# DeltaNet chunk chain handled by pairs of heads, cached values summed on TensorE, and constant matmuls in the first stages

**Profiler page.** One profiled execution on the slowest core, in us unless ns is written; L12 is line 12 of the kernel. 1 busy time (PEld: TensorE's weight loads), 2 busy tenths in 40 slices (PEclk: granted clock), 3 DMA queues, 4 the chain that ended last, 5 costly groups with the idle time before them and its releaser, 6 DMA issues.

```text
span 587.4 us, 8561 instructions; the slowest of 8 cores (577.5 to 587.4 us)
## 1 busy us (share of the span) xinstructions
PE 504.7 (86%) x3610; PEld 478.5 (81%) x3610; DVE 231.4 (39%) x462; ACT 184.6 (31%) x268; POOL 117.4 (20%) x88
## 2 busy tenths in 40 slices
PE   0145988798989899999999999999629999999995
PEld 0025987798889899797989898988629999999995
DVE  0499297544536942325541022386403200000002
ACT  2384423677634447421313123112102120000003
POOL 2062421111150003611111022623460000000000
PEclk9997999699999989899999999599858999999999
DMA  4920211022232972511006019336997999993001
GB/s 135 223 80 0 73 37 36 2 71 57 66 95 88 318 235 82 140 37 37 2 0 162 21 42 313 95 92 203 316 258 251 320 339 336 320 356 148 1 1 37
DMA packets 59758, 79.67 MB, mean 136 GB/s; under 512 B 15788, under 2 KB 44608, under 8 KB 59720
## 3 DMA queue, kind: packets, MB, share of 16 engines
q1 hardware_dynamic: 51368, 71.50, 40.0%
q0 software_dynamic: 1536, 4.21, 2.5%
q10 hardware_dynamic: 6816, 3.41, 1.9%
HBM read 70.15 MB, written 8.97 MB: 135 GB/s over the span
## 4 chain that ended last, share of the span: by engine, by line
PE 61%; DVE 19%; issue 7%; ACT 7%; DMA 5%; SPq 0%; DVEq 0%; ACTq 0%
PE PS L1618 10%; PE PS L1623 10%; PE PS L1456 6%; PE PS L1457 6%; PE PS L1461 6%; DVE acc L1000 4%; DMA x_all<-xT 4%; DVE x_all L934 3%; PE PS L1551 2%; PE PS L1526 2%; PE PS L1536 2%; PE PS L1355 1%; DVE acc L999 1%; PE PS L1354 1%; PE PS L1515 1%
## 5 line engine op out<-in xcount | busy, mean ns | idle before, releaser
L1456 PE MATMUL PS<-act_hi,hi_a 128*128 128x342 f32 x384 | 127.2, 335 | 0.8 <-ACT hi_a L686 0.8
L1457 PE MATMUL PS<-act_lo,hi_a 128*128 128x342 f32 x384 | 123.3, 325 | 0.0
L401 POOL TENSOR_TENSOR lo_a<-raw_a,hi_a 128x1024 fp32r<-128x1024 f32 x16 | 42.4, 2651 | 213.1 <-ACT hi_a L686 213.1
L1456 PEld LDWEIGHTS PS<-act_hi,hi_a 128*128 128x128 f32 x384 | 74.3, 193 | 2.0 <-issue 1.9
L1457 PEld LDWEIGHTS PS<-act_lo,hi_a 128*128 128x128 f32 x384 | 74.5, 194 | 1.0 <-issue 1.0
L1461 PE MATMUL PS<-act_hi,lo_a 128*128 128x342 f32 x384 | 68.7, 321 | 0.0
L1461 PEld LDWEIGHTS PS<-act_hi,lo_a 128*128 128x128 f32 x384 | 62.5, 190 | 0.0
L1618 PE MATMUL PS<-a_t,raw_c 128*128 128x130 f32 x512 | 59.1, 275 | 0.0
L1623 PE MATMUL PS<-u_t,raw_c 128*128 128x130 f32 x512 | 58.8, 275 | 0.0
L1618 PEld LDWEIGHTS PS<-a_t,raw_c 128*128 128x128 f32 x512 | 58.2, 191 | 0.0
L1623 PEld LDWEIGHTS PS<-u_t,raw_c 128*128 128x128 f32 x512 | 58.0, 191 | 0.0
(11 more groups left out here) (291 smaller groups left out, 787.0 us busy)
## 6 DMA issues: line engine op xcount, KB each, us to landing
raw_c<-wup SPq DMA_DIRECT2D x32, 512.0 KB, 11.8
raw_c<-wdn SPq DMA_DIRECT2D x32, 512.0 KB, 10.9
raw_a<-win SPq DMA_DIRECT2D x23, 512.0 KB, 4.9
x_all<-xT SPq DMA_DIRECT2D x3, 1368.0 KB, 21.4
wo_t<-wo SPq DMA_DIRECT2D x8, 512.0 KB, 12.8
spare_a<-win SPq DMA_DIRECT2D x6, 512.0 KB, 7.1
kn_d<-nat SPq DMA_DIRECT2D x4, 512.0 KB, 3.4
kn_g<-kn_d SPq DMA_DIRECT2D x8, 256.0 KB, 4.8
```

The lines of the kernel that those rows point to most:

```text
L401: eng.tensor_tensor(lo, raw, hi.bitcast(F32), ALU.subtract).then_inc(w_lo_done, 1)
L1456: pe.matmul(out, hi[:, k, 0:m], act_hi[:, k, cs], start=(k == 0), stop=False)
L1457: pe.matmul(out, hi[:, k, 0:m], act_lo[:, k, cs], start=False, stop=False)
```

**Timings so far.**

| what | value |
|---|---|
| time, median of 3 runs | 589.76 us (588.41 to 592.13) |
| the profiled execution's own time | 589.16 us |
| its span, slowest core (core 3) | 587.4 us |
| spans of the 8 cores | 577.5 to 587.4 us |
| mean granted TensorE clock of the cores | 0.945 to 0.952 |
| TensorE matmul busy | 504.7 us (86%) |
| VectorE, ScalarE, GpSimd busy | 231.4, 184.6, 117.4 us |

**Reference program.**

```python
def fox_attend(q, k, v, dq, dk, q_pos, k_pos):
    '''Softmax attention with forgetting bias D[t]-D[s]; q (B,Q,H,D), k/v (B,K,H,D), dq (B,Q,H), dk (B,K,H).'''
    s = jnp.einsum('bqhd,bkhd->bhqk', q, k).astype(jnp.float32) * (HD_A ** -0.5)
    bias = jnp.swapaxes(dq, 1, 2)[:, :, :, None] - jnp.swapaxes(dk, 1, 2)[:, :, None, :]
    causal = k_pos[None, :] <= q_pos[:, None]
    s = jnp.where(causal, s + bias, -jnp.inf)
    p = jax.nn.softmax(s, axis=-1)
    return jnp.einsum('bhqk,bkhd->bqhd', p.astype(v.dtype), v)

def gdn_chunked(q, k, v, g, beta, s0):

...
    decay = jnp.exp(jnp.where(incl, gc[..., :, None] - gc[..., None, :], -jnp.inf))
    kk = jnp.einsum('bhnid,bhnjd->bhnij', k, k)
    a = jnp.eye(C, dtype=jnp.float32) + jnp.where(strict, bt[..., :, None] * kk * decay, 0.0)
    rhs = jnp.concatenate([v * bt[..., None], k * (bt * jnp.exp(gc))[..., None]], axis=-1)
    sol = lax.linalg.triangular_solve(a, rhs, left_side=True, lower=True, unit_diagonal=True)
    u, w = sol[..., :DV_B], sol[..., DV_B:]
    qk = jnp.where(incl, jnp.einsum('bhnid,bhnjd->bhnij', q, k) * decay, 0.0)
    qg = q * jnp.exp(gc)[..., None]
    kg = k * jnp.exp(gc[..., -1:] - gc)[..., None]
    gl = jnp.exp(gc[..., -1])

    def step(S, xs):
        u_n, w_n, qk_n, qg_n, kg_n, gl_n = xs
        v_new = u_n - jnp.einsum('bhcd,bhde->bhce', w_n, S)
        o = jnp.einsum('bhcd,bhde->bhce', qg_n, S) + jnp.einsum('bhcs,bhse->bhce', qk_n, v_new)
        S = S * gl_n[..., None, None] + jnp.einsum('bhcd,bhce->bhde', kg_n, v_new)
        return S, o

    xs = tuple(jnp.moveaxis(t, 2, 0) for t in (u, w, qk, qg, kg, gl))
    s_fin, o = lax.scan(step, s0, xs)
    o = jnp.moveaxis(o, 0, 2)
    return jnp.moveaxis(o, 1, 3).reshape(B, L, H_B, DV_B), s_fin

def sample_layer(x, ck, cv, clf, page_table, conv_state, ssm_state,
...
    k_all = jnp.concatenate([ck[page_table].reshape(DB, P, H_A, HD_A).astype(k.dtype), k], axis=1)
    v_all = jnp.concatenate([cv[page_table].reshape(DB, P, H_A, HD_A).astype(v.dtype), v], axis=1)
    lf_all = jnp.concatenate([clf[page_table].reshape(DB, P, H_A).astype(jnp.float32), lf], axis=1)
    d_all = jnp.cumsum(lf_all, axis=1)
    q_pos = P + jnp.arange(T, dtype=jnp.int32)
    k_pos = jnp.arange(P + T, dtype=jnp.int32)
    fo = fox_attend(q, k_all, v_all, d_all[:, P:], d_all, q_pos, k_pos)
```

**Modification.** The chain works in two pairs of heads: each link signals after two heads, in banks 4 and 5, one for each pair. The value pages get buffers of their own, GpSimd issues one value gather after each product of a key page, and the weighting and adding of value pages leave GpSimd: `spv` is 32 matmuls (4 heads, 8 pages) with the probabilities as the moving operand, and moves from pass 4, stage 2 to pass 3, stage 4. In pass 0 each of the six stages ends in three 128x128 matmuls of `ident` and `ones` into bank 4, which nothing reads. The output projection's tiles are laid out over five stages of the last pass, loads of chunks 2 and 3 wait for later signals, and the first MLP loads wait for `spv`.

```diff
@@ -78,7 +78,7 @@
     (0, 0): ("av", 3), (0, 1): ("pv", 3), (0, 2): ("ot", 0), (0, 3): ("qb", 0), (0, 4): ("dec7", 0),
     (1, 0): ("bias", 0), (1, 1): ("pred", 0), (1, 2): ("outer", 0), (1, 3): ("qk7", 0), (1, 4): ("so", 0),
     (2, 2): ("mxt", 0), (2, 3): ("mall", 0), (2, 5): ("psum", 0),
-    (4, 2): ("spv", 0),
+    (3, 4): ("spv", 0),
...
@@ -275,7 +275,10 @@
         at += 5 * 2048
         OT = place("OT", [P, H, NO], at)
         OQ = place("OQ", [P, H, NO], at + 2080)
-        assert at + 4160 <= RING_A
+        at += 4160
+        value_at = [at + 2048 * i for i in range(5)] + [RING_A + 16384 + 2048 * i for i in range(3)]
+        assert at + 5 * 2048 <= RING_A
+        v_page = [place(f"v_page{j}", [P, MIX], a) for j, a in enumerate(value_at)]
...
+        def half(f, q):
+
+            return PS[:, 4 + f, 256 * q:256 * q + 256].rearrange("p (h d) -> p h d", h=2)
...
                 if c >= 4:
-                    sp.wait_ge(s_made, c - 3)
+                    sp.wait_ge(s_made, 2 * (c - 3))
...
-            sp.wait_ge(y5_ready, 1)
+            sp.wait_ge(x5_ready, 1)
             load_chunk(2)
             load_triangles(4)
-            sp.wait_ge(x5_ready, 1)
+            sp.wait_ge(x6_ready, 1)
             load_chunk(3)
             load_triangles(5)
...
-            sp.wait_ge(prod_ready, 1)
+            sp.wait_ge(prod_ready, 2)
             sp.wait_ge(x6_ready, NT)
+            sp.wait_ge(aux_taken, taken(("spv", 0)))
...
-            def gather_pages(src, s):
-
-                for j in range(NPG):
-                    if j >= 2:
-                        pool.wait_ge(s[j % 2], 16 * (j // 2))
-                    gather(pages, src, j, s[j % 2])
-                for i in range(2):
-                    pool.wait_ge(s[i], 16 * NPG // 2)
+            def gather_page(dst, src, j, s):
+
+                if j >= 2:
+                    pool.wait_ge(s[j % 2], 16 * (j // 2))
+                gather(dst, src, j, s[j % 2])
...
-            def cached_values(j0, j1):
-
-                for j in range(j0, j1):
-                    last = pool.tensor_tensor(pages[:, j, :].rearrange("p (h d) -> p h d", h=H), pages[:, j, :].rearrange("p (h d) -> p h d", h=H),
-                                              per_head(pp[:, j, :]), ALU.mult)
-                last.then_inc(pv_made, 1)
-
-            gather_pages(cache_k, kpage_in)
+            for j in range(NPG):
+                gather_page(pages[:, j, :], cache_k, j, kpage_in)
             pool.wait_ge(aux_taken, taken(("qb", 0)))
             for j in range(NPG):
+                pool.wait_ge(kpage_in[j % 2], 16 * (j // 2 + 1))
                 last = pool.tensor_tensor(pages[:, j, :], pages[:, j, :], qb[:, :], ALU.mult)
-            last.then_inc(prod_ready, 1)
-            pool.wait_ge(score_ready, 2)
-            gather_pages(cache_v, vpage_in)
-            pool.wait_ge(sp_ready, 1)
-            cached_values(0, NPG)
-
-            pool.wait_ge(pv_made, 1)
-            for i, w in enumerate((4, 2)):
-                pool.tensor_tensor(pages[:, 0:w, :], pages[:, 0:w, :], pages[:, w:2 * w, :], ALU.add).then_inc(pv_added, 1)
-                pool.wait_ge(pv_added, i + 1)
+                if j % 4 == 3:
+                    last.then_inc(prod_ready, 1)
+                gather_page(v_page[j][:, :], cache_v, j, vpage_in)
...
+            def pair_of(f):
+                return slice(2 * f, 2 * f + 2)
+
             def residual(c):
 
-                dve.wait_ge(ks_made, c)
                 dve.wait_ge(g_in[c % 4], chunk_in(c))
                 if c >= 3:
-                    dve.wait_ge(u_made, c - 1)
-                for h in range(H):
-                    last = dve.scalar_tensor_tensor(RHS[c % 2][:, h, :], heads(4)[:, h, :], minus_r[:, c, h:h + 1], bv_g[:, c % 4, h, :],
-                                                    ALU.mult, ALU.add)
-                last.then_inc(rhs_ready, 1)
+                    dve.wait_ge(u_made, 2 * (c - 1))
+                for f in range(2):
+                    dve.wait_ge(ks_made, 2 * (c - 1) + f + 1)
+                    for h in (2 * f, 2 * f + 1):
+                        last = dve.scalar_tensor_tensor(RHS[c % 2][:, h, :], half(f, 0)[:, h - 2 * f, :], minus_r[:, c, h:h + 1], bv_g[:, c % 4, h, :],
+                                                        ALU.mult, ALU.add)
+                    last.then_inc(rhs_ready, 1)
 
             def new_values(c):
 
-                dve.wait_ge(u_made, c + 1)
                 if c >= 2:
-                    dve.wait_ge(s_made, c - 1)
-                if c == NT - 1:
-                    dve.tensor_copy(VN[c % 2][:, :, :], heads(5)).then_inc(vn_ready, 1)
-                    dve.wait_ge(s_made, c)
-                s = (c + 1) % 2 if c == NT - 1 else c % 2
-                dve.tensor_tensor(VN[s][:, :, :], heads(5), per_head(kgs[:, c, :]), ALU.mult).then_inc(vn_ready, 1)
+                    dve.wait_ge(s_made, 2 * (c - 1))
+                for f in range(2):
+                    dve.wait_ge(u_made, 2 * c + f + 1)
+                    dst, src = VN[c % 2][:, pair_of(f), :], half(f, 1)
+                    if c == NT - 1:
+                        dve.tensor_copy(dst, src).then_inc(vn_ready, 1)
+                    else:
+                        dve.tensor_tensor(dst, src, per_head(kgs[:, c, pair_of(f)]), ALU.mult).then_inc(vn_ready, 1)
+
+            def last_values():
...
+                if c:
+                    dve.wait_ge(s_ready, 2 * c)
+                for f in range(2):
+                    dve.wait_ge(s_made, 2 * c + f + 1)
+                    if c == 0:
+                        dve.tensor_copy(ST[:, pair_of(f), :], half(f, 0)).then_inc(s_ready, 1)
+                        continue
+                    for h in (2 * f, 2 * f + 1):
+                        last = dve.scalar_tensor_tensor(ST[:, h, :], ST[:, h, :], el[:, c, h:h + 1], half(f, 0)[:, h - 2 * f, :], ALU.mult, ALU.add)
+                    last.then_inc(s_ready, 1)
...
                 if name == "spv":
-                    pe.wait_ge(pv_added, 2)
+                    pe.wait_ge(sp_ready, 1)
+                    for i in range(2):
+                        pe.wait_ge(vpage_in[i], 16 * NPG // 2)
                     for h in range(H):
-                        for j in range(2):
-                            last = pe.matmul(PS[:, 7, h:h + 1], pages[:, j, h * P:(h + 1) * P], ones[:, 0:1], start=(j == 0), stop=(j == 1))
+                        for j in range(NPG):
+                            last = pe.matmul(PS[:, 7, h:h + 1], v_page[j][:, h * P:(h + 1) * P], pp[:, j, h:h + 1], start=(j == 0), stop=(j == NPG - 1))
...
             def state_keys(c):
 
-                pe.wait_ge(s_ready, c)
                 if c >= 2:
-                    pe.wait_ge(rhs_ready, c - 1)
-                for h in range(H):
-                    last = pe.matmul(heads(4)[:, h, :], ckT[:, h, chunk(c)], ST[:, h, :], start=True, stop=True)
-                last.then_inc(ks_made, 1)
+                    pe.wait_ge(rhs_ready, 2 * (c - 1))
+                for f in range(2):
+                    pe.wait_ge(s_ready, 2 * (c - 1) + f + 1)
+                    for h in (2 * f, 2 * f + 1):
+                        last = pe.matmul(half(f, 0)[:, h - 2 * f, :], ckT[:, h, chunk(c)], ST[:, h, :], start=True, stop=True)
+                    last.then_inc(ks_made, 1)
 
             def u(c):
 
                 pe.wait_ge(x6_ready, c + 1)
                 pe.wait_ge(g_in[c % 4], chunk_in(c))
                 if c:
-                    pe.wait_ge(vn_ready, c)
-                    pe.wait_ge(rhs_ready, c)
-                for h in range(H):
-                    last = pe.matmul(heads(5)[:, h, :], XT4[:, c * H + h, :], RHS[c % 2][:, h, :] if c else bv_g[:, 0, h, :], start=True, stop=True)
-                last.then_inc(u_made, 1)
+                    pe.wait_ge(vn_ready, 2 * c)
+                for f in range(2):
+                    if c:
+                        pe.wait_ge(rhs_ready, 2 * (c - 1) + f + 1)
+                    for h in (2 * f, 2 * f + 1):
+                        last = pe.matmul(half(f, 1)[:, h - 2 * f, :], XT4[:, c * H + h, :], RHS[c % 2][:, h, :] if c else bv_g[:, 0, h, :],
+                                         start=True, stop=True)
+                    last.then_inc(u_made, 1)
 
             def state(c):
-                tail = c == NT - 1
-                pe.wait_ge(vn_ready, c + 1 + tail)
                 pe.wait_ge(g_in[c % 4], chunk_in(c))
                 if c:
-                    pe.wait_ge(s_ready, c)
-                for h in range(H):
-                    last = pe.matmul(heads(6)[:, h, :], kn_g[:, c % 4, h, :], VN[(c + tail) % 2][:, h, :], start=True, stop=True)
-                last.then_inc(s_made, 1)
+                    pe.wait_ge(s_ready, 2 * c)
+                for f in range(2):
+                    pe.wait_ge(vn_ready, 2 * NT + 1 if c == NT - 1 else 2 * c + f + 1)
+                    for h in (2 * f, 2 * f + 1):
```

(75 more changed lines are left out.)

**Estimate beforehand.** Between 350 and 450 us TensorE was taken to carry the triangular inverses and the chunk chain. 589.8 - 10 - 2 + 5 + 3 - 2 - 5 - 4 - 2 = 573, put at 575 us, range 568 to 582.

**After the run.** The edit saved 0.55% of the run time.

The changed kernel takes 589.75 us (median of 20 runs, 583.43 to 640.18) beside 590.24 us for the kernel before; the ratio of the comparable runs is 0.9945, interval 0.9923 to 0.9967. That is about 3 us faster, where 15 were forecast. (Some executions of either kernel are longer, as the cores of one die or of both were granted a lower clock; ratios and core medians leave those out.) The profiled execution took 589.78 us; its cores spread from 575.9 to 588.0 us. The median core took 579.4 us; for the kernel before it took 583.0 us in the series measured beside the first experiments. So most of the shortfall is there on every core and not only on the slowest. Part of the spread is older than the change: the input projection, which the change leaves alone, ended at 342.7 us on core 3 and at 350.5 us on core 0, and behind it the cores took 233.2 to 237.5 us.

A forecast was written before the change was run, and what follows sets the result against it.

The forecast's parts named there:

- a wait of 10 us for GpSimd removed: Last pass: TensorE no longer stands still for GpSimd's weighting and adding of value pages; 10 us saved.
- TensorE's idle time in the chain filled by pairs of heads: Chain links: VectorE and TensorE overlap inside a link; 2 us saved in passes 2 and 3, 5 in the last.
- 3 for the constant matmuls: Pass 0: 18 constants take 4 us of TensorE, gaps hide perhaps 1; 3 us added.
- +5 for the sum: spv: 32 one-column matmuls cost about 7 us in place of the old sum's 2 or so; 5 us added.
- the term of 4 us: Last pass: matmuls that ran there at half clock get faster; 4 us saved.
- its unlikely way to the other side: Clock half through passes 1 to 3: spv costs 12 us, constants bring nothing, about 597 us; slower had chance 0.02.
- the clock's gain: Constants may keep the clock up around 372 us, where about 7 us were lost; late products leave 2 us saved.
- 2 were forecast for the pairs of heads: Passes 2 and 3: VectorE and TensorE overlap inside a link; 2 us saved.
- 5 were forecast: Last pass: pairs of heads, with output projection tiles filling TensorE's gaps; 5 us saved.

The follow-up runs named there:

- the first experiments: Early runs of the changed kernel with single alterations, timed beside the kernel before, whose median core took 583.0 us there; the text does not list which.

**Why the prediction was wrong.**

The prediction said 575 us (568 to 582), 15 us faster: a wait of 10 us for GpSimd removed, TensorE's idle time in the chain filled by pairs of heads, against 5 us for the larger sum over the value pages and 3 for the constant matmuls. Measured was a ratio of 0.9945, about 3 us. The direction was right, the size was not.

**Main cause: the one-column matmuls bring TensorE's clock down, in the middle of the critical path.** The sum over the value pages was costed at 7 us for 32 matmuls, from four that took 0.95 us at full clock. On the eight cores it took 9.3 to 12.3 us (mean 10.8). Some 1.5 to 5 us after its start the granted clock fell from 1.00 to 0.50 (2.4 to 1.2 GHz), with TensorE busy without a gap but moving one column a matmul, and came back 3.7 to 6.3 us behind its end; links of the chain in between took about 2.0 us each in place of 0.9. With nothing altered but the number of columns (128 copies of the same column, the same 32 matmuls) the sum took 7.3 us on every core, no core lost its clock there, and the median core went from 579.4 to 573.8 us, about 6 of the 12 us that were missing. On cores with the same clock up to the sum, the MLP began 108.5 us behind the input projection with one column and 100.8 us with 128, 7.7 us earlier. The time of the slowest core alone shows it less well (0.989, 0.980 to 0.998, beside 0.9945), but a second pair of kernels, alike but for the columns, gave 0.9824 and 0.9946 with intervals that do not meet. Over all the profiled kernels 38 of 38 cores fell during a one-column sum and none of 31 during a 128-column one.

The step that failed is the term "+5 for the sum". The old sum took 3.5 us, so the new one added 7.3 us, and the stretch from its end to the MLP was 2 to 3 us longer than with 128 columns (28.7 against 26.0 us in the mean); what the sum does to the clock was put at nothing. With it went most of the term of 4 us to be got back from matmuls at half clock in the last pass, as that pass again began at half clock. A clock at half during the sum stood in the prediction only as its unlikely way to the other side, and there as one that lasts from the passes before; here the clock was full when the sum began and fell during it. The Trainium skill, TensorE: Matmul & The Clock Gate, "HAM oscillation — how this bites in real kernels", tells of clocks lost to waits between short bursts of matmuls. The gaps in the next paragraph agree with that; the fall inside the sum came without any gap.

**A second stretch at half clock takes more from some cores.** On three of eight cores (588.0, 582.7 and 583.3 us) the last key product came so late that VectorE, and behind it TensorE, waited; TensorE stood still for 2.4 to 5.3 us, the clock fell to 0.50, and the stretch from the scores to the sum took 26.2 us in place of 20.8. The prediction had seen that the products alternate with gathers and would end later, and that this would swallow part of the clock's gain; it took 390 us for their end, measured 385 to 397 us, and it didn't see that the wait itself can cost the clock. With 128 columns this happened on five cores; the three spared took 568 to 570 us and began the MLP 12.8 us earlier than the kernel before (100.8 us behind the projection against 113.6 in the mean of eight cores). So with both stretches gone most of the forecast 15 us is there. The kernel's time follows the second stretch only in part: the second slowest core of the changed kernel, at 586.3 us, did not have it, and the slowest had also ended its input projection last, at 350.5 us (342.7 to 349.5 on the others). With five of the eight products left out besides the 128 columns, only one core was left with the gap and the kernel came to 0.9824. How much of this last step is the late products is not settled: the intervals (0.980 to 0.998 and 0.976 to 0.989) overlap, and with one column in the sum the same omission changed nothing (0.9946), as three cores were still late. That the gap brings the fall is supported by company and not shown. At this place 12 cores of 12 with a gap of 1.1 us or more fell and none of 20 without, and a kernel that moved VectorE's wait elsewhere got a 2.0 us gap there and fell behind it on five of eight cores. But a gap of 1.9 us later on, ahead of the last tiles of the output projection, was followed by a fall on only 11 of 32 cores.

**The constants came out about as forecast.** The 18 matmuls that nothing reads were to hold off a stretch at half clock that every core of the kernel before has early in the chain. Forecast were 3 us of cost and 2 us of gain. Without them that stretch at half clock began 17 to 19 us behind the projection and lasted 13.6 us or more on 15 of 16 cores; in the changed kernel it began at 20.6 to 21.8 us and lasted 10.2 us on four cores, 13.7 and 17.1 us on three, and was absent on one. Read at the start of the next chunk's first link, that is 2.7 us of cost and 1.6 us of gain. Taking them out gave 0.9912 (0.9876 to 0.9948) and a median core of 577.6 instead of 579.4 us, so they were not worth having. On the one core that kept its clock the time was lost again waiting for products (5.3 us of gap), as the prediction had argued.

**What held.** The wait for GpSimd is gone: 10.1 us on the slowest core, but 5.7 to 10.1 us and 8.3 in the mean of the eight, so 10 was a little much for the usual core. From the reduced scores to the link after which the change puts the sum, both at full clock, the cores without a second stretch took 21.0 us where the kernel before took 22.4 on all eight, 1.4 us less, where 2 were forecast for the pairs of heads. In the 55 us from 60 us behind the projection TensorE had stood still for 4.9 to 5.4 us besides the long wait; of that 0.04 us is left, and 5 were forecast. The reading behind that term was wrong all the same: the 2.0 of 4 us that it took for idle time of the chain, from 424 to 428 us, were the beginning of the long wait, as TensorE stopped at 426.0 us. That the 5 us came out is luck in part. Some was given back: with the output projection's tiles moved forward, TensorE waits 1.9 us for the last VectorE step in place of 0.5. No run tried the pairs of heads or the order of the tiles alone, so what each of the two gave is not shown.

**Where the way out is not.** Issuing all products first, to end them sooner, made the kernel slower than before (1.0041, interval 1.0004 to 1.0078): VectorE's operation on 128x4 elements with both inputs in SBUF took 5.4 to 10.0 us in place of 0.16, until GpSimd's eight products were through.

**What to carry to other kernels.**

Cost a run of narrow matmuls by what it does to the clock behind it as well as by its own time: read the granted clock through it, and try the same matmuls with more columns, which here were faster. On eight cores look at the whole spread of spans, and at the point where the changed part begins on each: with 128 columns the median core gained 1.6% and the kernel 1.1%, as the slowest core sets the time. Before moving work to or within GpSimd, list the two-input SBUF operations of VectorE that fall beside it.

**What the runs showed of the hardware that was not expected.**

- TensorE counted 4.00 of 4.00 us busy and the clock still fell to 0.50, with nothing but 128x1 matmuls running; with 128x128 ones in the same place it stayed at 1.00, and the 64 passes took 7.3 us in place of 9.3 to 12.3.
- A VectorE operation of 0.16 us was held for up to 10.0 us over a row of eight GpSimd products, not only for the one that was running.
- Eighteen matmuls that nothing reads, put ahead of a stretch at half clock, made it begin later and shortened it from 13.7 to 10.2 us on 19 of 40 cores, and still cost more than they gave.
- Cores that run the same program differ by more than the change is worth: over the changed kernel's compared executions a core took from 572.4 to 589.4 us, and which core was slowest changed from one to the next.
